# Stick-breaking attention in pairs of heads, with logits two heads ahead

**Profiler page.** The page is one execution under the profiler, slowest core; times in us unless marked ns, Lnnn a source line. Parts: engine busy times, 40 slices in busy tenths (PEclk is TensorE's granted clock), DMA queues, the critical chain, the costliest instruction groups (busy, mean ns, idle before and its releaser), DMA issues.

```text
span 2661.2 us, 26434 instructions
## 1 busy us (share of the span) xinstructions
PE 2497.2 (94%) x10224; PEld 1318.4 (50%) x10224; DVE 863.1 (32%) x1547; ACT 552.9 (21%) x1098; POOL 235.8 (9%) x185
## 2 busy tenths in 40 slices
PE   7999899997999999978899799989999989999997
PEld 3444446543444444444874586454555434544443
DVE  2244511114333233345543563053102133333233
ACT  1121300211111111133221322074002111111112
POOL 0004200001000000002541353000000010000000
PEclk9999899998999999989999899989999989999998
DMA  5210204212999999830001001002131159999995
GB/s 213 95 64 32 111 0 158 80 47 96 422 419 411 418 418 417 363 127 32 1 33 63 32 2 64 32 0 111 73 117 64 34 230 417 420 416 413 417 418 207
DMA packets 35708, 498.09 MB, mean 187 GB/s; under 512 B 3888, under 2 KB 3888, under 8 KB 5808
## 3 DMA queue, kind: packets, MB, share of 16 engines
q1 hardware_dynamic: 34944, 494.40, 45.4%
q0 software_dynamic: 688, 2.62, 0.2%
HBM read 494.91 MB, written 2.10 MB: 187 GB/s over the span
## 4 chain that ended last, share of the span: by engine, by line
PE 89%; DVE 5%; ACT 3%; POOL 1%; issue 1%; DMA 0%; PEldq 0%; DVEq 0%; PEld 0%; ACTq 0%; POOLq 0%
PE bank L905 17%; PE bank L666 10%; PE bank L924 9%; PE bank L1993 8%; PE bank L1445 6%; PE bank L851 5%; PE bank L2077 5%; PE bank L444 4%; PE bank L2003 3%; PE bank L939 2%; PE bank L940 2%; PE bank L429 2%; PE bank L470 2%; PE bank L1497 2%; PE bank L2170 1%
## 5 line engine op out<-in xcount | busy, mean ns | idle before, releaser
L905 PE MATMUL bank<-weights,arena 128*64 128x512 f32 x2048 | 445.0, 592 | 1.6 <-DVE arena L952 1.6
L905 PEld LDWEIGHTS bank<-weights,arena 128*64 128x64 f32 x2048 | 146.1, 137 | 294.1 <-issue 292.0
L666 PE MATMUL bank<-weights,arena 128*128 128x512 f32 x640 | 276.1, 593 | 3.4 <-ACT arena L541 1.4
L924 PE MATMUL bank<-weights,arena 128*64 128x512 f32 x1024 | 233.4, 598 | 0.0
L1993 PE MATMUL bank<-arena,weights 128*128 128x512 f32 x512 | 225.5, 596 | 0.8 <-DVE arena L2499 0.8
L666 PEld LDWEIGHTS bank<-weights,arena 128*128 128x128 f32 x640 | 121.3, 190 | 155.8 <-issue 150.2
L971 DVE TENSOR_TENSOR h<-h,bank 128x512 f32<-128x512 f32 x256 | 174.8, 688 | 62.2 <-PE bank L940 58.2
L1445 PE MATMUL bank<-arena,weights 128*128 128x512 f32 x384 | 167.2, 593 | 1.2 <-DVE arena L342 1.2
L1993 PEld LDWEIGHTS bank<-arena,weights 128*128 128x128 f32 x512 | 96.1, 191 | 114.5 <-issue 113.4
L960 DVE TENSOR_TENSOR arena<-arena,bank 128x512 f32<-128x512 f32 x32 | 22.0, 688 | 375.2 <-PE bank L905 375.2
L924 PEld LDWEIGHTS bank<-weights,arena 128*64 128x64 f32 x1024 | 67.8, 136 | 127.2 <-issue 127.2
(11 more groups left out here) (374 smaller groups left out, 3030.4 us busy)
## 6 DMA issues: line engine op xcount, KB each, us to landing
weights<-in_moe_w_gate SPq DMA_DIRECT2D x64, 2048.0 KB, 12.6
weights<-in_moe_w_up SPq DMA_DIRECT2D x64, 2048.0 KB, 16.4
weights<-in_moe_w_down SPq DMA_DIRECT2D x64, 2048.0 KB, 11.1
weights<-in_od_w_in SPq DMA_DIRECT2D x11, 2048.0 KB, 8.6
weights<-in_ev_w_in SPq DMA_DIRECT2D x8, 2048.0 KB, 18.3
weights<-in_xa_wk SPq DMA_DIRECT2D x4, 2048.0 KB, 9.7
weights<-in_xa_wq SPq DMA_DIRECT2D x4, 2048.0 KB, 12.4
weights<-in_xa_wv SPq DMA_DIRECT2D x4, 2048.0 KB, 15.7
```

Of the source, the lines that this page charges most:

```text
L666: mm = pe.matmul(bank, t[:, i * P:(i + 1) * P], w[:, c % 4, n * 512:(n + 1) * 512], start=c == 0, stop=c == len(tiles) - 1)
L905: mm = pe.matmul(bank[e * CAP:(e + 1) * CAP, :], self.xsT[:, c, e * CAP:(e + 1) * CAP], wt[:, c, :], start=c == 0, stop=c == KD - 1)
L924: mm = pe.matmul(k.banks[4 + n][e * CAP:(e + 1) * CAP, :], self.hT[:, m, e * CAP:(e + 1) * CAP], wt[:, m, n * 512:(n + 1) * 512], start=m ...
```

**Old kernel.**

| | before |
|---|---|
| time, median of 3 runs | 2663.81 us (2662.78 to 2664.4) |
| profiled execution, its time | 2663.11 us |
| profiled execution, its span | 2661.2 us |
| PE busy over the span | 94% |
| DVE, ACT, POOL busy | 32%, 21%, 9% |
| first logits matmul to last values (chain) | 1741.22 to 1827.34 us |
| 1750 to 1760 us: PE, DVE, ACT busy of 10 us; granted clock | 10.00, 7.10, 9.91; 0.72 |
| 1760 to 1770 us | 7.86, 8.71, 9.12; 0.96 |
| 1770 to 1780 us | 9.83, 4.32, 8.59; 0.70 |
| 1810 to 1820 us | 9.99, 7.56, 9.51; 1.00 |

**Task.**

```python
def stick_breaking_mixer(q, k, v):      # after the split into 8 heads, 128-query blocks
    ...
    logits = jnp.einsum('bhqd,bhkd->bhqk', qb, k).astype(jnp.float32) * scale
    q_pos = blk * SB_BLOCK + jnp.arange(SB_BLOCK)
    earlier = k_pos[None, :] < q_pos[:, None]
    log_keep = jnp.where(earlier, jax.nn.log_sigmoid(-logits), 0.0)
    log_between = lax.cumsum(log_keep, axis=3, reverse=True) - log_keep
    log_w = jnp.where(earlier, jax.nn.log_sigmoid(logits) + log_between, -jnp.inf)
    return jnp.einsum('bhqk,bhkd->bhqd', jnp.exp(log_w).astype(v.dtype), v)
```

**Modification.** The stage works on pairs of heads. Exp of both, then Ln of both stand together on ScalarE. The copy out of PSUM moves from ScalarE to VectorE, so that the logits take banks of ring R, shared with the sums between. Sizes, Exp, Ln and the softplus add are one instruction of 1280 columns for each head where there were four. The diagonal mask of the softplus moves to GpSimd. The logits are made two heads ahead, the values two heads behind, with four buffers for the softplus and five for the logits.

```diff
--- before.py
+++ after.py
@@ -1861,6 +1861,17 @@
     return a, r
 
 
+def stick_turns():
+
+    turns = [("logits", 0), ("logits", 1)]
+    for p in range(SBH // 2):
+        for h in (2 * p, 2 * p + 1):
+            if h + 2 < SBH:
+                turns.append(("logits", h + 2))
+            turns.append(("between", h))
+    return turns
+
...
@@ -1875,10 +1886,11 @@
 
     A_TURNS, R_TURNS = half_turns()
     A_HALF, R_HALF = len(A_TURNS), len(R_TURNS)
+    STICK_TURNS = stick_turns()
     W_BLOCKS = 0
     PLACES = (1, 3, 4, 5, 2)
-    A_JOBS = 2 * A_HALF + 12 + 8 * 5
-    R_JOBS = 8 + 3 + 2 * R_HALF + 32 + 8 + MemoryRows.R_JOBS
+    A_JOBS = 2 * A_HALF + 12 + SBH
+    R_JOBS = 8 + 3 + 2 * R_HALF + 64 + 8 + MemoryRows.R_JOBS
...
-        return [k.at(16384, 1280), slot[:, 0:1280]], [k.at(17664, 1280), k.at(18944, 1280), slot[:, 1280:2560]]
+        sps = [k.at(16384 + 1280 * j, 1280) for j in range(3)] + [slot[:, 0:1280]]
+        return sps, [slot[:, 1280:2560], slot[:, 2560:3840]] + [k.at(1280 * j, 1280) for j in range(3)]
+
+    def stick_r(self, key, hh, j):
+
+        return (self.r0 + 11 + 2 * self.R_HALF + 4 * self.STICK_TURNS.index((key, hh)) + j)
...
@@ -2154,11 +2171,12 @@
 
         def logits(hh):
             m, at = hh // 2, SBD * (hh % 2)
-            for kt in reversed(range(NT)):
-                bank, free = k.A.fill()
-                pe.wait_ge(k.A.free, free)
+            for j, kt in enumerate(reversed(range(NT))):
+                assert k.R.filled == self.stick_r("logits", hh, j)
+                bank, free = k.R.fill()
+                pe.wait_ge(k.R.free, free)
                 pe.matmul(bank[:, 0:self.width(kt)], self.sk[at:at + SBD, m, kt * P:(kt + 1) * P],
-                          self.sq[at:at + SBD, m, kt * P:SEQ], start=True, stop=True).then_inc(k.A.full, 1)
+                          self.sq[at:at + SBD, m, kt * P:SEQ], start=True, stop=True).then_inc(k.R.full, 1)
 
@@ -2168,7 +2186,7 @@
                 pe.wait_ge(k.R.free, free)
                 for later in range(kt, NT):
                     mm = pe.matmul(bank[:, (later - kt) * P:self.width(kt)],
-                                   k.c("lower") if later == kt else k.c("ones"), self.span(sps[hh % 2], later),
+                                   k.c("lower") if later == kt else k.c("ones"), self.span(sps[hh % 4], later),
                                    start=later == kt, stop=later == NT - 1)
                 mm.then_inc(k.R.full, 1)
 
@@ -2179,16 +2197,18 @@
             pe.wait_ge(k.A.free, free)
             for kt in range(NT):
                 mm = pe.matmul(bank[at:at + SBD, kt * P:SEQ], self.sv[:, kt, hh * SBD:(hh + 1) * SBD],
-                               self.span(lgs[hh % 3], kt), start=kt == 0, stop=kt == NT - 1)
+                               self.span(lgs[hh % 5], kt), start=kt == 0, stop=kt == NT - 1)
             mm.then_inc(k.A.full, 1)
 
         logits(0)
+        logits(1)
         for hh in range(SBH):
-            if hh < SBH - 1:
-                logits(hh + 1)
+            if hh + 2 < SBH:
+                logits(hh + 2)
             between(hh)
-            if hh:
-                values(hh - 1)
+            if hh >= 2:
+                values(hh - 2)
+        values(SBH - 2)
         values(SBH - 1)
         pe.wait_ge(k.A.free, k.A.all())
         pe.wait_ge(k.R.free, k.R.all())
@@ -2308,34 +2328,43 @@
             act.wait_ge(k.A.full, full)
             act.activation(self.mixT[at:at + SBD, 8 + hh // 2, :], bank[at:at + SBD, :], ACT.Copy).then_inc(k.A.free, 1)
 
-        r0 = self.r0 + 11 + 2 * self.R_HALF
         sps, lgs = self.stick_buffers()
 
-        def softplus(hh):
-
-            for kt in reversed(range(NT)):
-                bank, full = k.A.empty()
-                act.wait_ge(k.A.full, full)
-                act.activation(self.span(lgs[hh % 3], kt), bank[:, 0:self.width(kt)], ACT.Copy).then_inc(k.A.free, 1)
+        def exp_sizes(hh):
+            act.wait_ge(self.sa, hh + 1)
+            act.activation(sps[hh % 4], sps[hh % 4], ACT.Exp, scale=-1.0).then_inc(self.se, 1)
+
+        def log(hh):
+            act.wait_ge(self.se, 4 * (hh // 2) + hh % 2 + 1)
+            act.activation(sps[hh % 4], sps[hh % 4], ACT.Ln, bias=1.0).then_inc(self.se, 1)
+
+        def weights(hh):
             for j, kt in enumerate(reversed(range(NT))):
-                act.wait_ge(self.sa, 4 * hh + j + 1)
-                sp = self.span(sps[hh % 2], kt)
-                act.activation(sp, sp, ACT.Exp, scale=-1.0).then_inc(self.se, 1)
-            for j, kt in enumerate(reversed(range(NT))):
-                act.wait_ge(self.se, 8 * hh + j + 1)
-                sp = self.span(sps[hh % 2], kt)
-                act.activation(sp, sp, ACT.Ln, bias=1.0).then_inc(self.se, 1)
-
-        softplus(0)
-        for hh in range(SBH):
-            if hh < SBH - 1:
-                softplus(hh + 1)
-            for j, kt in enumerate(reversed(range(NT))):
-                act.wait_ge(k.R.free, k.R.stored(r0 + 4 * hh + j + 1))
-                lt = self.span(lgs[hh % 3], kt)
+                act.wait_ge(k.R.free, k.R.stored(self.stick_r("between", hh, j) + 1))
+                lt = self.span(lgs[hh % 5], kt)
                 act.activation(lt, lt, ACT.Exp).then_inc(self.sw, 1)
-            if hh:
-                store_values(hh - 1)
+
+        for step in (exp_sizes, log):
+            step(0)
+            step(1)
+        for p in range(SBH // 2):
+            a, b = 2 * p, 2 * p + 1
+            if p:
+                weights(b - 2)
+            if b + 2 < SBH:
+                exp_sizes(a + 2)
+            weights(a)
+            if b + 2 < SBH:
+                exp_sizes(b + 2)
+            if p:
+                store_values(a - 2)
+            if b + 2 < SBH:
+                log(a + 2)
+                log(b + 2)
+            if p:
+                store_values(b - 2)
+        weights(SBH - 1)
+        store_values(SBH - 2)
         store_values(SBH - 1)
 
 
@@ -2504,41 +2533,52 @@
         k, link = self.k, self.k.dlink
         mask = k.c("supper")
         sps, lgs = self.stick_buffers()
-        a0 = self.a0 + 2 * self.A_HALF + 12
 
         def sizes(hh):
 
             for j, kt in enumerate(reversed(range(NT))):
-
-                dve.wait_ge(k.A.free, k.A.stored(a0 + 4 * hh + max(hh - 2, 0) + j + 1))
-                sp, lt = self.span(sps[hh % 2], kt), self.span(lgs[hh % 3], kt)
-                dve.scalar_tensor_tensor(sp, lt, -1.0, lt, ALU.mult, ALU.max).then_inc(self.sa, 1)
+                bank, full = k.R.empty()
+                dve.wait_ge(k.R.full, full)
+                dve.tensor_copy(self.span(lgs[hh % 5], kt), bank[:, 0:self.width(kt)]).then_inc(k.R.free, 1)
+            dve.wait_ge(k.R.free, k.R.stored(k.R.emptied))
+            dve.scalar_tensor_tensor(sps[hh % 4], lgs[hh % 5], -1.0, lgs[hh % 5], ALU.mult, ALU.max).then_inc(self.sa, 1)
 
         def softplus(hh):
-
-            for j, kt in enumerate(reversed(range(NT))):
-                dve.wait_ge(self.se, 8 * hh + 4 + j + 1)
-                sp, lt = self.span(sps[hh % 2], kt), self.span(lgs[hh % 3], kt)
-                link(dve.scalar_tensor_tensor(sp, lt, 0.0, sp, ALU.max, ALU.add))
-                dve.tensor_tensor(sp[:, 0:P], sp[:, 0:P], mask, ALU.mult).then_inc(self.ssp, 1)
-
-        sizes(0)
-        softplus(0)
-        for hh in range(SBH):
-            if hh < SBH - 1:
-                sizes(hh + 1)
+            dve.wait_ge(self.se, 4 * (hh // 2) + 2 + hh % 2 + 1)
+            dve.scalar_tensor_tensor(sps[hh % 4], lgs[hh % 5], 0.0, sps[hh % 4], ALU.max, ALU.add).then_inc(self.spm, 1)
+
+        def subtract(hh):
             for kt in reversed(range(NT)):
-                lt = self.span(lgs[hh % 3], kt)
+                lt = self.span(lgs[hh % 5], kt)
                 bank, full = k.R.empty()
                 dve.wait_ge(k.R.full, full)
                 dve.tensor_tensor(lt, lt, bank[:, 0:self.width(kt)], ALU.subtract).then_inc(k.R.free, 1)
-            if hh < SBH - 1:
-                softplus(hh + 1)
+
+        def mask_weights(hh):
             for j, kt in enumerate(reversed(range(NT))):
-
                 dve.wait_ge(self.sw, 4 * hh + j + 1)
-                lt = self.span(lgs[hh % 3], kt)
+                lt = self.span(lgs[hh % 5], kt)
                 dve.scalar_tensor_tensor(lt[:, 0:P], lt[:, 0:P], 1.0, mask, ALU.min, ALU.mult).then_inc(self.swm, 1)
+
+        for step in (sizes, softplus):
+            step(0)
+            step(1)
+        for p in range(SBH // 2):
+            a, b = 2 * p, 2 * p + 1
+            more = b + 2 < SBH
+            if more:
+                sizes(a + 2)
+            if p:
+                mask_weights(b - 2)
+            subtract(a)
+            if more:
+                sizes(b + 2)
+            mask_weights(a)
+            subtract(b)
+            if more:
+                softplus(a + 2)
+                softplus(b + 2)
+        mask_weights(SBH - 1)
 
 
     def pool(self, pool):
```

(11 more changed lines are left out.)

**Predicted.** TensorE was taken to bound the stage; a later start of the first sums, three stalls and 18.3 us of final work put the last values 3.3 us later, tail unchanged: 2667.0 us, range 2661 to 2673.

**Effect.** The edit hardly moved the run time (+0.33%).

| | before | changed |
|---|---|---|
| time, median of 13 runs | 2664.16 us (2655.61 to 2665.27) | 2673.09 us (2669.03 to 2675.02) |
| profiled execution, its span | 2661.2 us | 2671.4 us |
| the stage, first logits to last values | 86.17 us | 95.51 us |
| TensorE busy in the stage | 79.56 us | 79.77 us |
| TensorE idle in the stage (difference) | 6.61 us | 15.74 us |

The changed kernel is slower: the ratio is 1.0033, with a 95% interval of 1.0024 to 1.0042. The stage is 9.34 us longer in the two profiles, and that answers for the difference of the medians (8.9 us). The 13 executions of the changed kernel fall into nine of 2672.65 to 2675.02 us at a mean granted clock of 0.968 or 0.969, the profiled one among them, and four of 2669.03 to 2669.77 us at 0.971 or 0.972, while 12 of the 13 before took 2662.78 to 2665.27 us.

A forecast was written before the change was run, and what follows sets the result against it.

The forecast's parts named there:

- TensorE bounds the stage: In the changed stage, TensorE needs 9.18 us a head while heads come 9.46 apart late; at most about 13 us can be won.
- ScalarE's relief: One table load fewer per head and copies moved to VectorE: ScalarE falls to 5.9 us a head, steady heads gain about 0.3.
- The beginning grows: Head 0's sums between wait for both softplus adds and head 2's logit copies, starting near 1756.3 us, not 1749.46.
- Waits of 2.3, 0.6 and 1.6 us ahead of heads 2, 4 and 6: TensorE stalls before the sums of these heads, each for two logarithms and two adds made in a row.
- the clock is taken as full: Head 0's sums take about 7.7 us at low clock after the gap before them; sums 1 are then counted at 4.53.
- The forecast stage: First logits to last values: the last values end near 1830.7 us instead of 1827.4, 3.3 us later.
- Within 0.2%: Whole kernel's time stays within 0.2% of the time before; chance 0.52.
- slower by over 0.2%: Whole kernel becomes slower by over 0.2%; chance 0.35.
- The way to a faster kernel: A two-head queue keeps TensorE fed after the first gap, without the three stalls, clock rising at once: 2659.4 us; faster 0.13.

**Why the prediction was right about the mechanism and short on its size.**

**Main cause.** TensorE bounds this stage, and the change made it wait: it was idle for 15.7 us where it had been for 6.6, with 79.8 and 79.6 us busy. The waits stand at the head of each pair of heads, because the sums of the pair's first head come only after work of the second: its Exp stands ahead of the first's Ln on ScalarE, and its add ahead of the copies that free the PSUM banks on VectorE. With the pairing alone undone, and the copies on VectorE, the masks on GpSimd and the logits two heads ahead all kept, TensorE was idle for 4.1 us, the stage took 77.9 us for 95.5, and the kernel 2651.15 us, against 2673.09 changed and 2664.16 before. Of the 6.7 us by which the first sums came later into the stage (15.0 for 8.3), the pairing holds 4.3: VectorE's second add ahead of the copies 1.2, ScalarE's second Exp ahead of the first Ln 3.1. The other 2.4 stayed with the pairing undone; what in the change makes them was not separated. Moving only VectorE's second add behind the copies gave 2666.60 us.

**TensorE bounds the stage, ScalarE's relief is worth about 0.3 us a head: right.** ScalarE's busy time fell by 25.9 us, and the stage did not get shorter for it. Where no wait stood between them, heads came 9.18 us apart with the pairing undone, for 9.45 late in the stage before.

**The beginning grows by about 7 us, the first sums start near 1756.3 us at a low clock: right.** They started at 1756.75 in a stage that began 0.56 us later, so at 1756.2 on that scale, and took 7.63 us where 7.7 were forecast. That the price was met so closely is in part luck: without masks the same sums, behind the same wait of 7.5 us, took 7.60 us in one execution and 6.00 in another.

**Waits of 2.3, 0.6 and 1.6 us ahead of heads 2, 4 and 6: right for two.** Measured were 2.55, 0.73 and 3.22. Head 2's sums began at 1775.6 on the same scale (forecast: 1775.8). Head 6's wait is double. The forecast counted logarithms and adds there and put the mask at nothing; on GpSimd the first mask took 1.65 us, and with the masks left out the wait was 1.5 us. Ahead of the other pairs the slow mask costs next to nothing, for the bank is free only 0.1 to 0.2 us sooner: with the masks left out those waits stayed at 7.5, 2.5 and 0.7 us.

**After the first gap the clock is taken as full: this step failed.** The forecast prices all sums after the first at 4.53 us. Those of heads 2 and 6 took 6.47 us, 1.94 more each, behind waits of 2.55 and 3.22 us. The trace of before had shown the same, behind a wait of 2.3 us and logits that already ran slowly (2.07 us for 1.12):

```profile
1770.17 2.07 PE bank L2160 x2
1772.23 6.44 PE bank L2170 x20
```

The forecast stage was 3.3 us longer, the measured one 9.3; of the 6.0 between them 3.9 are these two stretches, about 1.6 head 6's longer wait (3.22 for 1.6), the rest small terms. The length of the wait alone does not say whether the clock falls. With the second add behind the copies, head 6's sums behind 3.22 us took 4.79 us, and head 2's, behind only 1.37, took 6.47; without masks head 2's took 6.36 us in one execution and 7.34 in another, behind the same 2.53. So the 3.9 us are those of the one profiled execution of the changed kernel. Whether its four executions of 2669.03 to 2669.77 us were spared them, or gained elsewhere, is open, as none of them was profiled.

**The outcome.** "Within 0.2%", held likeliest at 0.52, missed, and "slower by over 0.2%", at 0.35, came true. The way to a faster kernel that the prediction named, with TensorE fed and no stall behind the first gap, came only with the pairing undone. The measured 2673.09 us lies 0.09 us above the upper end of the range, 2673, and 6.1 us above the forecast of 2667.0.

**What the runs showed of the hardware.**

**A small GpSimd multiply took over three times as long beside a long VectorE instruction with two SBUF inputs.** The multiply puts the mask on a 128 x 128 tile. Count, then min/median/max in ns, first and last start in us, for 24 of the 32 masks of the changed kernel:

```profile
L2615 POOL TENSOR_TENSOR arena<-arena,consts x24: 446/454/1702, 1755.1 to 1817.5; 128x128 f32<-128x128 f32 x24
```

With the pairing undone, where copies out of PSUM or subtractions of a PSUM bank follow each add:

```profile
L2601 POOL TENSOR_TENSOR arena<-arena,consts x24: 448/456/462, 1751.1 to 1801.0; 128x128 f32<-128x128 f32 x24
```

The first mask of the changed kernel began at 1755.06 us, ran beside VectorE's second add, which ended at 1756.38, and took 1.63 us; 0.45 is usual. With the pairing undone none took over 0.47. The Trainium skill, "GPSIMD Engine Reference", section "8. Key points", names contention of the shared SBUF interfaces with VectorE instructions "with two SBUF inputs"; the trace agrees, and puts 1.2 us on one mask. Whether the length of the VectorE instruction matters beside its inputs was not separated.

**Values of neighbouring heads overlap on TensorE.** One head's take 2.30 us; at the end of the stage with the pairing undone those of heads 5, 6 and 7 took 5.4 us together (1813.38 to 1818.81), and not 6.9. They write PSUM partitions 64 to 127, 0 to 63 and 64 to 127. The Trainium skill, "TensorE: Matmul & The Clock Gate", section "Why this matters for your kernels", has small-M matmuls (M below 128 output partitions) use different columns of the array when their outputs start at different PSUM partitions, and gives a gain for tiles of 32; that this is the reason here was not tested.

**Unchanged stages move by 2 to 3 us between executions.** Two profiles of one kernel differed by 2.8 us ahead of the changed stage and by 2.5 behind it, with granted clocks of 0.969 and 0.972 over the span. A difference of medians of 4 us or so has to be read in the changed stage, not in the whole, and there the waits are steadier than the busy time: the waits ahead of the sums were the same to 0.1 us in both profiles, the sums of heads 0 and 2 differed by 1.6 and 1.0 us.
